# Splitting each head's search on VectorE in two, and dealing out the first V gathers in pairs

### Which function is being tuned?

```python
def peer_block(xb, w_q, sub_keys, expert_u, expert_v):
    q = jnp.einsum('td,de->te', xb, w_q).reshape(tb, PEER_HEADS, 2, D_HALF)
    s = jnp.einsum('thpc,hpkc->thpk', q, sub_keys).astype(jnp.float32)
    sv, si = lax.top_k(s, PEER_TOPK)
    cand = sv[:, :, 0, :, None] + sv[:, :, 1, None, :]
    cv, ci = lax.top_k(cand.reshape(tb, PEER_HEADS, PEER_TOPK * PEER_TOPK), PEER_TOPK)
    i1 = jnp.take_along_axis(si[:, :, 0, :], ci // PEER_TOPK, axis=-1)
    i2 = jnp.take_along_axis(si[:, :, 1, :], ci % PEER_TOPK, axis=-1)
    expert = (i1 * N_KEYS + i2).reshape(tb, PEER_HEADS * PEER_TOPK)
    g = jax.nn.softmax(cv, axis=-1).reshape(tb, PEER_HEADS * PEER_TOPK)
    act = jax.nn.gelu(jnp.einsum('tkd,td->tk', expert_u[expert], xb), approximate=False)
    w = (g * act).astype(xb.dtype)
    return jnp.einsum('tk,tkd->td', w, expert_v[expert])
```

### What does the change do?

The search of a head, `retrieve`, is cut in two functions. `retrieve_keys` takes the top 16 of both score lists, `retrieve_pairs` does all that follows (the 256 sums, their top 16, the expert numbers). In a round with two heads the first ran whole after product 10 and the second after product 19; now the first runs in halves after products 9 and 13, the second after 17 and 20. With three heads the places were 6, 14, 22, and are now 8 and 11, 14 and 17, 20 and 23. On GpSimd the first eight V gathers stood four before U gather 17 and four before U gather 26; now two stand before each of 16, 20, 24 and 27. The instructions are the same.

```diff
             def gather_first(k):
 
-                for g in range(k, k + 4):
+                for g in range(k, k + 2):
                     m = tile_at(g)
                     gather_v(g, v_idx[0][:, m:m + 1])
...
-                    if n == 0 and i == 17:
-                        pool.wait_ge(v_idx_ready, 1)
-                        gather_first(0)
-                    if n == 0 and i == 26:
-                        gather_first(4)
+                    if n == 0 and i in (16, 20, 24, 27):
+                        if i == 16:
+                            pool.wait_ge(v_idx_ready, 1)
+                        gather_first(2 * (16, 20, 24, 27).index(i))
...
-            def retrieve(hd):
+            def retrieve_keys(hd):
...
                     own.did(dve.max_index(top_i[:, p, 8:16], top_v[:, p, 8:16], s_less[:, p, :]))
 
+                return own
+
+            def retrieve_pairs(hd, own):
+
+                h, n = hd % 2, hd // 2
                 own.did(dve.tensor_tensor(
...
-                retrieve(hd)
+                retrieve_pairs(hd, retrieve_keys(hd))
...
-                places = (6, 14, 22) if len(heads) == 3 else (10, 19)[:len(heads)]
+                keys_at, pairs_at = ((8, 14, 20), (11, 17, 23)) if len(heads) == 3 else ((9, 17)[:len(heads)], (13, 20)[:len(heads)])
...
-                    if k in places:
-                        search(heads[places.index(k)])
+                    if k in keys_at:
+                        keys_found = retrieve_keys(heads[keys_at.index(k)])
+                    if k in pairs_at:
+                        hd = heads[pairs_at.index(k)]
+                        retrieve_pairs(hd, keys_found)
+                        if hd % 2:
+                            lower(hd // 2)
```

### What did one profiled run look like?

How to read it: one execution, slowest core, us unless ns; L and a number is a source line. 1 busy time by engine, 2 the same in 40 slices (tenths; PEclk the granted TensorE clock), 3 DMA queues, 4 the chain that set the end, 5 groups by cost and what they waited for, 6 DMA issues and landing times.

```text
span 3073.8 us, 28074 instructions
## 1 busy us (share of the span) xinstructions
PE 1805.0 (59%) x9033; PEld 911.8 (30%) x9033; DVE 1953.5 (64%) x5181; ACT 407.4 (13%) x1087; POOL 1973.0 (64%) x2119
## 2 busy tenths in 40 slices
PE   6974666764666667556676654454555555444335
PEld 3743334432333334223333321122222222111001
DVE  1258666656666765666665566677777777777542
ACT  1022010111210101221010111010101111110001
POOL 0036666666666666676666667777677777776775
PEclk9987888876788888678888766766667666675567
DMA  9769999999999999999999999999999999999998
GB/s 335 257 240 379 405 406 405 405 404 413 407 398 406 407 407 402 409 401 406 407 396 406 405 413 404 407 402 413 376 395 396 413 404 404 407 392 390 413 413 347
DMA packets 372130, 1206.14 MB, mean 392 GB/s; under 512 B 38393, under 2 KB 86817, under 8 KB 371986
## 3 DMA queue, kind: packets, MB, share of 16 engines
q0 software_dynamic: 298336, 1083.65, 88.6%
q1 hardware_dynamic: 68610, 117.82, 10.7%
q10 hardware_dynamic: 5040, 2.90, 0.4%
HBM read 1195.46 MB, written 8.76 MB: 392 GB/s over the span
## 4 chain that ended last, share of the span: by engine, by line
DMA 33%; DVE 23%; POOL 19%; issue 10%; PE 9%; ACT 1%; POOLq 0%; ACTq 0%; DVEq 0%
DMA v_all<-in_expert_v_dram,v_idx 13%; DMA wide<-in_expert_u_dram,u_idx 12%; POOL v_all L1263 9%; DMA u_rows<-in_expert_u_dram,u_idx 7%; POOL wide L1251 6%; PE ps_y L2024 5%; DVE wide L1728 4%; POOL u_rows L1251 3%; DVE u_rows L1728 2%; DVE pick L1681 2%; PE ps_a L1966 2%; DVE pick L1687 1%; DVE pick_f L1692 1%; DVE top_i L1646 1%; DVE top_i L1653 1%
## 5 line engine op out<-in xcount | busy, mean ns | idle before, releaser
L2024 PE MATMUL ps_y<-v_all,spread 128*32 128x512 f32 x4032 | 811.6, 947 | 1071.3 <-DMA v_all<-in_expert_v_dram,v_idx 1061.5
L1263 POOL DMA_INDIRECT v_all<-in_expert_v_dram,v_idx x1008 | 955.0, 947 | 447.3 <-issue 275.6
L1728 DVE CUSTOM_DVE_ANT_0 wide<-wide,ps_x 128x1024 f32<-128x1024 f32 x684 | 822.5, 1219 | 578.4 <-DMA wide<-in_expert_u_dram,u_idx 545.2
L1251 POOL DMA_INDIRECT wide<-in_expert_u_dram,u_idx x684 | 646.2, 945 | 306.9 <-issue 173.1
L2024 PEld LDWEIGHTS ps_y<-v_all,spread 128*32 128x32 f32 x4032 | 160.0, 146 | 1503.7 <-issue 1485.9
L1728 DVE CUSTOM_DVE_ANT_0 u_rows<-u_rows,ps_x 128x1024 f32<-128x1024 f32 x340 | 410.7, 1219 | 268.4 <-DMA u_rows<-in_expert_u_dram,u_idx 253.2
L1251 POOL DMA_INDIRECT u_rows<-in_expert_u_dram,u_idx x340 | 321.0, 944 | 148.7 <-issue 84.8
L1966 PE MATMUL ps_a<-wide,h2T 128*128 128x256 f32 x1024 | 267.6, 419 | 10.0 <-ACT h2T L1380 5.4
L1966 PEld LDWEIGHTS ps_a<-wide,h2T 128*128 128x128 f32 x1024 | 210.9, 212 | 113.0 <-issue 71.8
L1836 PE MATMUL ps_m<-hT,w_ring 128*128 128x256 f32 x768 | 193.0, 408 | 0.0
L1836 PEld LDWEIGHTS ps_m<-hT,w_ring 128*128 128x128 f32 x768 | 155.2, 208 | 47.5 <-issue 26.1
(11 more groups left out here) (322 smaller groups left out, 1843.6 us busy)
## 6 DMA issues: line engine op xcount, KB each, us to landing
w_ring<-in_w_in_dram SPq DMA_DIRECT2D x60, 512.0 KB, 10.5
v_all<-in_w_ada_dram SPq DMA_DIRECT2D x24, 1024.0 KB, 7.6
v_all<-in_expert_v_dram,v_idx POOLq DMA_INDIRECT x1008, 8.8
w_ring<-in_w_out_dram SPq DMA_DIRECT2D x24, 512.0 KB, 10.5
wide<-in_expert_u_dram,u_idx POOLq DMA_INDIRECT x684
wide<-in_w_in_dram SPq DMA_DIRECT2D x5, 2048.0 KB, 21.5
out_rows<-in_x_prompt_dram SPq DMA_DIRECT2D x13, 512.0 KB, 7.2
wide<-in_w_q_dram SPq DMA_DIRECT2D x1, 6144.0 KB, 24.2
```

The lines of the kernel that those rows point to most:

```text
L1251: pool.indirect_dma_start(u_rows[g % URING][:, :], None, t["expert_u"][0], bass.IndirectOffsetOnAxis(ap=idx, axis=0)).then_inc(u_landed[g ...
L1263: pool.indirect_dma_start(home[:, :], None, t["expert_v"][0], bass.IndirectOffsetOnAxis(ap=idx, axis=0)).then_inc(landed, 16)
L1728: dve.tensor_tensor_reduce(rows[:, :], rows[:, :], x, 1.0, 0.0, ALU.mult, ALU.add, acc).then_inc(done, 1)
L2024: last = pe.matmul(ps_y[32 * j:32 * j + 32, c * HALF:(c + 1) * HALF], spread[n % 2][:, 32 * m:32 * m + 32], homes[j][0][:, c * HALF:(c + 1 ...
```

### How long did it take before?

| | |
|---|---|
| time, median of 3 runs | 3078.46 us (3077.2 to 3082.27) |
| the profiled execution: its own time, its span | 3075.6 us, 3073.8 us |
| busy: PE, DVE, ACT, POOL | 1805.0, 1953.5, 407.4, 1973.0 us |
| bytes moved, mean rate over the span | 1206.14 MB, 392 GB/s |
| GB/s in the first five of 40 slices of the span | 335 257 240 379 405 |
| share of the chain that ended last: DMA, DVE, POOL, issue, PE | 33%, 23%, 19%, 10%, 9% |

### Faster or slower?

The edit saved 0.54% of the run time.

The kernel with the change takes 3061.81 us (median of 4 runs, 3060.64 to 3063.86), beside 3078.7 us before in the same measurement. The ratio is 0.9946, with a 95% interval of 0.9931 to 0.9961. That is 16.9 us saved.

A forecast was written before the change was run, and what follows sets the result against it. The prediction took DMA transfers to set the pace where the searches act: 0 us from the three-search rounds, near 3 us of the first round's 3.8 us missing traffic, all reaching the end. It gave 3075 us, range 3067 to 3082.

The forecast's parts named there:

- the transfers set the pace late in the kernel: 2250 to 2650 us, three searches a round: DMA engines 1.01 busy at 402 GB/s, VectorE busy 303.14 of 400 us.
- nothing could be won there: Three-search rounds, 2250 to 2650 us: splitting the search gives back 0 us.
- the gathers in flight cover a search: 2250 to 2650 us: gathers already issued keep the DMA engines busy during a search, so splitting it gains 0 us.
- a few tenths of a per cent for small holes: 2250 to 2650 us: the most that splitting could win if small holes hide in the mean rate.
- a search of 8 us drains nothing by itself in these rounds: Three-search rounds: the transfers stay full through a whole search, so its length costs 0 us.
- 3 us forecast: First round: near 3 us expected from splitting its 8.06 us stop and dealing V tiles in twos, all reaching the end.
- the traffic missing there against 402 GB/s: First round, 235 to 300 us: terms of 1.1, 1.0 and 1.7 us, together 3.8 us that can be won.
- The holes there: First round: 313 GB/s in 235 to 240 us, 318 in the next 5, as a search holds U buffers 8.06 us.
- The forecast's way to a loss: A round's second search ends one product later, next indices come late: 31 rounds lose 0.3 us each, 3087 us; slower 0.11.

### Why was the prediction wrong?

**The main cause.** The gain of 16.9 us comes from ten rounds late in the kernel, those with three heads: from gelu to gelu, a mark that comes once a round, the ten took 854.0 us before and 839.2 us after. There the search after product 6 came too early: VectorE waited for its scores (29.8 us over ten rounds, up to 8.5 us in one) and then searched for 7.9 us without a break. So there was a stop of 9 to 16 us in which VectorE took no product and no U buffer came free; in seven of the ten rounds the buffers were spent, GpSimd stopped issuing and the transfers thinned out, at the worst to 93 GB/s for 5 us. The mean rate from 2000 to 2800 us was 398 GB/s and became 407. The worst of the ten rounds alone gave 6.1 us of the gain. The change shortened the stop twice over. Running the first search, still whole, after product 8 in place of 6 gave 3062.25 us against 3079.1; splitting the searches at their old places gave 3062.38 us. Either is enough by itself, and they do not add.

**That the transfers set the pace late in the kernel was right; that nothing could be won there was the step that failed.** It was argued that 1.01 of busy time and 402 GB/s in 2250 to 2650 us mean that the gathers in flight cover a search. But full is not 1.00 in this profile: undisturbed stretches read 1.03 and 412 to 416 GB/s. A mean of 402 over 400 us is a stretch at 413 with holes of 400 x 11/413 = 11 us in it. Cut into stretches of 4 us, it shows four holes, one down to 228 GB/s at 2270 to 2274 us, between others of 402 to 422. The deepest hole of the kernel lies just outside it, with 17 GB/s at 2184 to 2188 us. The prediction did allow a few tenths of a per cent for small holes in that mean, and then put 0 us for these rounds in the sum, where 16.9 us were measured.

**That a search of 8 us drains nothing by itself in these rounds was right, and it hid the cause.** In the run with whole searches and the first one after product 8, there are still three unbroken searches a round and no loss. The length that counts is that of the stop, and a wait for the scores stood in front of one search of three. The page of the kernel before had it: VectorE idle for 37.9 us until scores came, of which 29.8 us fall in these ten rounds. The prediction says nothing of it. Beside it the same page has 545.2 and 253.2 us of waits for U tiles in the two kinds of buffer. Those longer waits are in the main the transfers' own pace; the short one was the upset.

**Why holes are not made up.** GpSimd issues a gather each 0.94 + 0.30 = 1.24 us. A tile of 524288 bytes at 413 GB/s takes 1.27 us. In a round of 64 gathers the issue is thus ahead by 64 x 0.03 = 1.9 us at most, an estimate from these rows, and what a longer stop takes is gone. With the first search two products earlier the waits grew by 55.8 us and the time by 58.3 us. While weights are still loaded (to 1733 us), most rounds take 91 to 94 us from one gelu to the next, against 79 us of issue (64 x 1.24). There GpSimd has time to spare: it waited 240 us in all for buffers from 300 to 1900 us in the kernel before, and both kernels moved 407 GB/s from 400 to 800 us. The Trainium skill, DMA: Bandwidth & Descriptors, in the section Anatomy of one DMA — SWDGE (gpsimd) path, says that a wait on a semaphore happens at the issuing engine before dispatch while the DMA engines only consume their queues; the trace agrees: while GpSimd waited 6.77 us for one product, with the buffers of the next three V gathers already free, the transfers fell to 17 GB/s in 2184 to 2188 us.

**The first round was mis-sized: 3 us forecast, nothing measured at the end.** The forecast added up the traffic missing there against 402 GB/s, 3.8 us, and expected near 3 us of it. 200 to 300 us went from 344 to 346 GB/s, 100 x 2/405 = 0.5 us, and a kernel with the first round as before also reads 346. The gelu of the first round came 1.4 us earlier (274.17 us against 275.54), but this did not last: that of the last round with two heads came at 1983.54 us, against 1982.56 before. With the first round and all rounds of two heads left as they were the time is 3061.55 us, against 3061.81 with the whole change. The holes there were read rightly, but the pair half alone is a stop of 5.7 us, and behind it GpSimd waits 2.64 us as before; the hole moved from 235 to 240 us into 240 to 245 us. The two parts of the change also pull against each other: V gathers in pairs with whole searches cost 2.7 us (3081.82 us against 3079.1), because four V tiles in a row had been what GpSimd issued during the search. With the searches split as well that loss is not seen.

**The way in which it might have become slower did not come about.** The forecast's way to a loss was that the second search of a round ends a product later and the indices for the next round come late, 9 us in all. From 250 to 3000 us GpSimd waited for indices once, for 0.6 us, in the changed kernel as in the one before, and with the split left out of the two-head rounds the time is 3061.55 us, the same as with it.

What stays open: there is no sharp stop at which the loss begins. Stops of 7.9 to 8.3 us cost nothing that shows; of four stops of 10.0 to 10.3 us in the kernel before, two left a hole and two none; those of 10.6 us and more all left one. Behind the stop of 8.9 us in the last of the ten rounds the rate falls to 360 GB/s, but there the changed kernel dips as well and needs the same 89.1 us. What decides between them was not looked into. The changed kernel still has holes of its own in these rounds (277 GB/s at 2370 to 2374 us), and their cause is open too.

### What carries over to other kernels?

Where transfers set the pace, compare their rate with the best stretch of the same trace and not with 1.00, and cut the mean into short stretches: 11 GB/s missing over 400 us were 11 us in four holes. Time the rounds one by one as well: the worst of ten held 6.1 of 14.8 us. Look for the longest time in which no buffer comes free, waits and work together, and cut either; once it was short enough here, further cuts gave nothing. And move a piece of work behind the moment when its input is ready before splitting it: one number did here what the whole change did.

### What was not expected of the hardware?

GpSimd's issue of indirect gathers (1.24 us each) and the DMA engines' time for one (1.27 us for 512 KB) are almost the same, so where transfers set the pace, a longer idle time of GpSimd became lost time nearly one to one (55.8 us more of waits for scores, 58.3 us more of time). While the gathers resumed after a hole, the rate was slow to return: with GpSimd issuing without a break from 2186.68 us on, 2190 to 2195 us moved 313 GB/s and 2195 to 2200 us 388, and only 2200 to 2205 us 415.
